# Expert outputs stored by choice and token instead of added into one row per token

**Trace summary.** One profiled execution on the slowest core, in us unless ns is written; L12 is line 12 of the kernel. 1 busy time (PEld: TensorE's weight loads), 2 busy tenths in 40 slices (PEclk: granted clock), 3 DMA queues, 4 the chain that ended last, 5 costly groups with the idle time before them and its releaser, 6 DMA issues.

```text
span 698.9 us, 9263 instructions
## 1 busy us (share of the span) xinstructions
PE 591.3 (85%) x3030; PEld 467.2 (67%) x3030; DVE 419.0 (60%) x663; ACT 301.7 (43%) x496; POOL 188.1 (27%) x211
## 2 busy tenths in 40 slices
PE   4879996999998999999999982699999979889600
PEld 4448875998994576677787861578787767677500
DVE  3438466776019656445554568489888868869311
ACT  5224241313111455445511311378888857568300
POOL 2040222111003000000300012326775546655421
PEclk9989997999999999999999986699999989999955
DMA  9992300332615076033346351867876999973248
GB/s 330 387 339 96 117 4 22 114 127 71 241 58 187 1 251 231 1 123 121 133 199 240 150 186 36 351 228 264 294 237 192 325 348 315 319 196 84 74 143 169
DMA packets 42882, 127.61 MB, mean 183 GB/s; under 512 B 6268, under 2 KB 8844, under 8 KB 36576
## 3 DMA queue, kind: packets, MB, share of 16 engines
q1 hardware_dynamic: 32448, 104.37, 40.2%
q0 software_dynamic: 9408, 22.26, 12.7%
q10 hardware_dynamic: 992, 0.55, 0.3%
HBM read 116.63 MB, written 21.53 MB: 198 GB/s over the span
## 4 chain that ended last, share of the span: by engine, by line
PE 46%; DMA 27%; DVE 11%; POOL 5%; issue 4%; ACT 2%; SPq 1%; POOLq 1%; ACTq 1%; DVEq 0%
DMA moe_rows<-rs,small 12%; DMA moe_rows<-vr,small 10%; PE bank L1358 9%; PE bank L1359 9%; PE bank L1360 9%; PE bank L1529 3%; DMA big<-w_ada 3%; POOL small L609 2%; PE bank L1491 2%; PE bank L1507 2%; PE bank L1474 2%; PE bank L1354 2%; DVE hu L1080 2%; PE bank L1579 1%; PE bank L1493 1%
## 5 line engine op out<-in xcount | busy, mean ns | idle before, releaser
L1358 PE MATMUL bank<-big_r 128*128 128x512 f32 (+1 forms) x264 | 101.5, 384 | 3.3 <-DVE hu_r L950 3.3
L1139 DVE TENSOR_TENSOR big_r<-big,big_r 128x2048 fp32r<-128x2048 f32 x40 | 91.3, 2285 | 6.0 <-ACT big_r L786 6.0
L786 ACT ACTIVATE big_r<-big 128x2048 fp32r (+1 forms) x40 | 76.7, 1919 | 30.8 <-issue 26.9
L1359 PE MATMUL bank<-big_r 128*128 128x512 f32 x200 | 80.2, 401 | 0.0
L1360 PE MATMUL bank<-big_r 128*128 128x512 f32 (+1 forms) x184 | 66.8, 363 | 0.0
L1360 PE MATMUL bank<-big_r,hu_r 128*128 128x512 f32 x160 | 64.4, 402 | 0.0
L1358 PEld LDWEIGHTS bank<-big_r 128*128 128x128 f32 x264 | 54.8, 208 | 10.0 <-issue 3.4
L1359 PEld LDWEIGHTS bank<-big_r 128*128 128x128 f32 x200 | 42.8, 214 | 6.6
L532 POOL TENSOR_TENSOR small<-small 128x8 f32<-128x8 f32 (+1 forms) x15 | 21.5, 1432 | 93.3 <-DVE small L976 59.0
L1360 PEld LDWEIGHTS bank<-big_r,hu_r 128*128 128x128 f32 x160 | 35.2, 220 | 5.7
L807 ACT ACTIVATE hu_r<-hu 128x2048 fp32r (+1 forms) x20 | 38.4, 1922 | 0.0
(11 more groups left out here) (264 smaller groups left out, 1398.0 us busy)
## 6 DMA issues: line engine op xcount, KB each, us to landing
big<-w SPq DMA_DIRECT2D x32, 1024.0 KB
big<-w_ada SPq DMA_DIRECT2D x12, 2048.0 KB, 14.6
hu<-w SPq DMA_DIRECT2D x16, 1024.0 KB
big<-w_in SPq DMA_DIRECT2D x5, 2048.0 KB, 9.7
big<-w_out SPq DMA_DIRECT2D x2, 2048.0 KB, 10.7
moe_rows<-zero SPq DMA_DIRECT2D x1, 2560.0 KB, 27.6
h_rows<-vr SPq DMA_DIRECT2D x5, 512.0 KB, 2.6
big<-moe_rows SPq DMA_DIRECT2D x5, 512.0 KB, 5.4
```

The source lines that it names most:

```text
L786: nc.scalar.activation(w13_hi[p][:, v, :], w13_raw(v, par), ACT.Copy).then_inc(w13_hi_ready, 1)
L1139: V.tensor_tensor(w13_lo[p][:, v, :], w13_raw(v, par), w13_hi[p][:, v, :].bitcast(F32), ALU.subtract).then_inc(w13_lo_ready, 1)
L1358: T.matmul(out, lhs[0], rhs[0], start=start, stop=False)
L1359: T.matmul(out, lhs[0], rhs[1], start=False, stop=False)
```

**Timings so far.**

| | us |
|---|---|
| median of 3 runs (694.55 to 706.58) | 699.14 |
| the profiled execution: its own time | 700.97 |
| the profiled execution: its span | 698.9 |
| PE busy (85% of the span) | 591.3 |
| DVE busy (60%) | 419.0 |
| ACT busy (43%) | 301.7 |
| POOL busy (27%) | 188.1 |

**Computes.**

```
x = x + g1 * (concat([a, sg]) @ w_out)                 # x1
h2 = rms_norm(x, norm2_w) * (1 + sc2) + sh2
s = sigmoid(h2 @ w_router)                             # best group of 4, then the top 2 experts in it
gates = s of the two, divided by their sum
hid = silu(h2 @ w1[e]) * (h2 @ w3[e]) * gate[e]        # D_EXPERT = 256
x = x + g2 * sum over the two experts of (hid @ w2[e])
```

**Patch.** Block outputs go to `slot_out`, which has a row for each choice (first or second expert) and token, so no two stores touch one row: they are plain, wait for no other store, and nothing is zeroed first. ScalarE's copy waits on a semaphore per buffer. The block count is odd instead of even: the loop has one block ahead of its pairs instead of two, and the count is `2*fewer + 3` where it was `2*more + 2`; it is rounded up from the count that the experts need. x1 goes to a scratch tensor and comes back to SBUF before the end; VectorE then adds both choices, multiplies by g2 and adds x1, tile by tile, and SyncE stores plainly, the last tile in halves. Ahead of the loop the matmuls that place the gates run behind the first block's transposes, and rounding of weights and of tokens takes turns. The table of row numbers takes three further small VectorE operations.

```diff
-SHARED = EXPERTS // 2 - 1
+FEWEST, MOST = EXPERTS // 2 - 1, MAX_BLOCKS // 2 - 1
...
-        moe_rows = nc.dram_tensor("moe_rows", (TOK, D), F32, kind="Internal").ap()
+        slot_out = nc.dram_tensor("slot_out", (2 * TOK, D), F32, kind="Internal").ap()
+        x1_rows = nc.dram_tensor("x1_rows", (TOK, D), F32, kind="Internal").ap()
...
# SyncE
-                if (kind, j) == ("in", 4):
-                    sp.wait_ge(zero_ready, 1)
-                    fill = moe_rows.rearrange("(p b) (v n) -> p (b v) n", p=P, n=256)
-                    sp.dma_start(fill, zero[:].unsqueeze(1).to_broadcast((P, fill.shape[1], 256))).then_inc(
-                        rows_zeroed, 16)
...
-                sp.dma_start(tile_rows(y_prompt, y_sample, t), x_sb[:, t, :]).then_inc(x1_out, 16)
+                sp.dma_start(x1_rows[t * P:(t + 1) * P], x_sb[:, t, :]).then_inc(x1_out, 16)
...
-            sp.wait_ge(w13_lo_ready, 4 * more + 4)
+            for t in (4, 0, 1, 2, 3):
+                if t == 0:
+                    sp.wait_ge(w13_lo_ready, sp.value_load(ends_i[0:1, 14:15], min_val=1, max_val=2 * MAX_BLOCKS) + 1)
+                sp.dma_start(x1_back[t], x1_rows[t * P:(t + 1) * P]).then_inc(x1_in, 16)
...
-            sp.wait_ge(y_stored, 32 * more + 32)
+            for p in range(2):
+                sp.wait_ge(y_stored[p], rows_out[p])
             for t in range(TILES):
-                sp.dma_start(y_fin[t], moe_rows[t * P:(t + 1) * P]).then_inc(back_in[t], 16)
-            sp.wait_ge(fin_out, 16 * TILES)
+                for j in range(2):
+                    sp.dma_start(y_in[t][j], slot_out[j * TOK + t * P:j * TOK + (t + 1) * P]).then_inc(back_in[t], 16)
+            for t in range(TILES):
+                if t < TILES - 1:
+                    sp.wait_ge(fin_ready, t + 1)
+                    sp.dma_start(tile_rows(y_prompt, y_sample, t), y_in[t][0]).then_inc(fin_out, 16)
+                    continue
+                for half in range(2):
...
# GpSimd
-                if isinstance(ahead, int):
-                    pool.wait_ge(rows_zeroed, 16)
-                else:
-                    pool.wait_ge(y_stored, 16 * ahead)
-                nc.gpsimd.tensor_copy(row1[p], gidx_up[:, bass.ds(up, 1)]).then_inc(row_ready, 1)
+                nc.gpsimd.tensor_copy(row1[p], sidx_up[:, bass.ds(up, 1)]).then_inc(row_ready, 1)
...
-                nc.gpsimd.indirect_dma_start(out=moe_rows, out_offset=bass.IndirectOffsetOnAxis(ap=row1[p], axis=0),
-                                             in_=y_sb[p], in_offset=None, bounds_check=TOK - 1,
-                                             oob_is_err=False, compute_op=ALU.add).then_inc(y_stored, 16)
+                nc.gpsimd.indirect_dma_start(out=slot_out, out_offset=bass.IndirectOffsetOnAxis(ap=row1[p], axis=0),
+                                             in_=y_sb[p], in_offset=None, bounds_check=2 * TOK - 1,
+                                             oob_is_err=False).then_inc(y_stored[p], 16)
...
-            for t in range(TILES):
-                pool.wait_ge(fin_ready, t + 1)
-                pool.dma_start(tile_rows(y_prompt, y_sample, t), y_fin[t], accum_op=ALU.add).then_inc(fin_out, 16)
...
# ScalarE
-                    act.wait_ge(y_stored, 16 * gone)
+                    act.wait_ge(y_stored[p], 16 * stored)
...
-            for v in range(2):
-                w13_rounded(1, v, 1, *weights)
-            hgT_rounded(0, 0)
-            hgT_rounded(1, 1)
+            for half in range(2):
+                w13_rounded(1, half, 1, *weights)
+                hgT_rounded(half, half)
...
# VectorE
             for t in range(TILES):
-                dve.wait_ge(back_in[t], 16)
-                V.tensor_tensor(y_fin[t], y_fin[t], g2b[:, LAT if t else CTX, :], ALU.mult).then_inc(fin_ready, 1)
+                f = y_in[t][0]
+                dve.wait_ge(back_in[t], 32)
+                link(V.tensor_tensor(f, f, y_in[t][1], ALU.add))
+                if t < TILES - 1:
+                    link(V.tensor_tensor(f, f, g2b[:, LAT if t else CTX, :], ALU.mult))
+                    V.tensor_tensor(f, f, x1_back[t], ALU.add).then_inc(fin_ready, 1)
+                    continue
...
# TensorE
             token_T(0, 0, 1)
+            gate_places()
             token_T(1, 1, 1)
...
-            for p in range(2):
-                pe_block(p, p, 2)
-            with pe.Fori(0, more - 1) as i:
-                for p in range(2):
-                    pe_block(2 * i + 2 + p, p, i + 3)
+            pe_block(0, 0, 2)
+            with pe.Fori(0, fewer) as i:
+                pe_block(2 * i + 1, 1, i + 2)
+                pe_block(2 * i + 2, 0, i + 3)
```

More of the change, by code:

```diff
@@ L102, in build @@
         w13_lo = [big_r[:, a:a + CHUNK].rearrange("p (v n) -> p v n", v=2) for a in (CHUNK, 4 * CHUNK)]
-        g2b = big[:, 0:2 * D].rearrange("p (c n) -> p c n", c=2)
-        y_fin = [big[:, (4 + t) * D:(5 + t) * D] for t in range(TILES)]
+        y_in = [[big[:, (4 + 2 * t + j) * D:(5 + 2 * t + j) * D] for j in range(2)] for t in range(TILES)]
         hu, hu_r = sb_both("hu", NORMS_AT + 3 * D)
@@ L112, in build @@
         bm = hu[:, 0:HEADS * 7 * P].rearrange("p (h v n) -> p h v n", h=HEADS, v=7)
+        g2b = hu[:, 4 * D:6 * D].rearrange("p (c n) -> p c n", c=2)
         bc = hu[:, 0:4 * D].rearrange("p (v c n) -> p v c n", v=2, c=2)
@@ L159, in build @@
         ada_s = sb("ada_s", [P, D])
+        x1_back = [big[:, t * D:(t + 1) * D] for t in range(4)] + [ada_s[:, :]]
         masks = {m: ada_s[:, i * P:(i + 1) * P] for i, m in enumerate(("left", "right", "from", "upto", "both"))}
@@ L179, in build @@
         zero = sb("zero", [P, 256])
-        small = sb("small", [P, 480])
+        small = sb("small", [P, 520])
         at = [0]
@@ L200, in build @@
         rsum = cut(8)
-        tokid = cut(5)
+        rowid = cut(10)
         brt = cut(16)
         slot_u = cut(10, None, U32)
-        last_pairs = cut(2, None, I32)
-        gidx_up = cut(28 + BEHIND, None, U32)
-        gidx = gidx_up[:, BEHIND:]
+        stored_i = cut(2, None, I32)
+        gidx = cut(28, None, U32)
+        sidx_up = cut(28 + BEHIND, None, U32)
+        sidx = sidx_up[:, BEHIND:]
         gslot = cut(28)
@@ L232, in build @@
         ring_in = [sem(f"ring_in{s}") for s in range(RING + 1)]
-        zero_ready, rows_zeroed, bias_ready = sem("zero_ready"), sem("rows_zeroed"), sem("bias_ready")
+        zero_ready, bias_ready = sem("zero_ready"), sem("bias_ready")
         fold_ready, ada1_done, bias_zeroed, rows_ready = [sem(n) for n in (
@@ L267, in build @@
             "hidT_hi_ready", "hidT_lo_ready", "w13_hi_ready", "w13_lo_ready", "w2_hi_ready", "w2_lo_ready")]
-        y_done, y_act, idx_ready, gather_table, row_ready, none_ready = [sem(n) for n in (
-            "y_done", "y_act", "idx_ready", "gather_table", "row_ready", "none_ready")]
-        y_stored, x1_out, g2_in = sem("y_stored"), sem("x1_out"), sem("g2_in")
+        y_done, y_act, idx_ready, gather_table, rows_table, row_ready, none_ready = [sem(n) for n in (
+            "y_done", "y_act", "idx_ready", "gather_table", "rows_table", "row_ready", "none_ready")]
+        y_stored = [sem(f"y_stored{p}") for p in range(2)]
+        x1_out, x1_in, g2_in = sem("x1_out"), sem("x1_in"), sem("g2_in")
         back_in = [sem(f"back_in{t}") for t in range(TILES)]
@@ L381, in build @@
         gates, gate_r = rcut(10), rcut(10)
+        far, rows_f = rcut(28), rcut(28)
         ends = rcut(2 * EXPERTS)
@@ L452, in _ @@
             sp.wait_ge(table_ready, 1)
-            more = sp.value_load(ebi[0:1, 27:28], min_val=SHARED, max_val=MAX_BLOCKS // 2 - 1)
+            rows_out = [sp.value_load(stored_i[0:1, p:p + 1], min_val=16, max_val=16 * MAX_BLOCKS) for p in range(2)]
             for e in range(2, EXPERTS + 1):
@@ L466, in _ @@
                     load2(e - 1, sp.value_load(ends_i[0:1, at_:at_ + 1], min_val=1, max_val=MAX_BLOCKS))
-            sp.wait_ge(w13_lo_ready, 4 * more + 4)
+            for t in (4, 0, 1, 2, 3):
+                if t == 0:
+                    sp.wait_ge(w13_lo_ready, sp.value_load(ends_i[0:1, 14:15], min_val=1, max_val=2 * MAX_BLOCKS) + 1)
+                sp.dma_start(x1_back[t], x1_rows[t * P:(t + 1) * P]).then_inc(x1_in, 16)
+            sp.wait_ge(w2_lo_ready, sp.value_load(ends_i[0:1, EXPERTS + 14:EXPERTS + 15], min_val=1, max_val=MAX_BLOCKS))
             for cnd in range(2):
                 sp.dma_start(g2b[:, cnd, :], ada_rows[5, cnd].partition_broadcast(P)).then_inc(g2_in, 16)
-            sp.wait_ge(y_stored, 32 * more + 32)
+            for p in range(2):
+                sp.wait_ge(y_stored[p], rows_out[p])
             for t in range(TILES):
-                sp.dma_start(y_fin[t], moe_rows[t * P:(t + 1) * P]).then_inc(back_in[t], 16)
-            sp.wait_ge(fin_out, 16 * TILES)
+                for j in range(2):
[6 more added lines that the diff above has]
+                for half in range(2):
```

(158 more changed lines are left out.)

**Forecast.** Waiting adding stores were taken to hold up the expert loop. Without them: first matmul at 445, plus 190 for 19 blocks, is 635; last store landed at 642; plus 27 for the end, 669 us, between 655 and 684.

**Effect.** New time over old: 0.9517, so faster.

The kernel after takes 665.53 us (median of 4 runs, 664.67 to 665.71) against 700.34 us before (4 runs on the same chip): a ratio of 0.9517, 95% interval 0.9471 to 0.9563, so 4.8% faster. The profiled execution took 664.67 us, its span is 662.9.

The account below looks back on a forecast made before the run.

Parts of the forecast that it names:

- The string of adding stores holds up the computation, and plain stores take the waits away.: Expert loop: each adding store waits for the one before, ScalarE's copy waits 15.0 and 4.3 us; plain stores end this.
- TensorE was done near 657 before.: End of the old expert loop: from 448.3 us to near 657, 209 us for 20 blocks, 10.4 us each.
- Block 20 is empty, the odd count drops one.: Expert loop: 19 blocks are needed, so the odd count drops one of the 20.
- The short last store: Old drain of stores: the last adding store takes 2.76 us against 7.51 earlier, taken to show an empty block 20.
- 10.0 us a block, not TensorE's 9.3.: New loop: weights through two buffers and nearly full ScalarE and VectorE keep blocks at 10.0 us; 19 make 190 us.
- Turns of rounding bring the first expert matmul to 445.: Ahead of the loop: alternating rounding lets the first expert matmul start some 3 us earlier, at 445 us.
- 7 us for the last store, 27 us for the end.: After TensorE's end: 6 to 7 us until the last store lands, then 27 us to the end, 24.7 before.
- The zero fill is worth nothing.: Early in the kernel, beside a busy TensorE: dropping the zero fill was claimed to gain nothing.
- The fear that 20 blocks were needed and the odd count would make 21: Expert loop: 21 blocks at 10.4 us give 697 us, no change; within 2% was given 0.07.

**Why the prediction came out right.**

The forecast was 669 us, measured were 665.5. The kernel is faster because its expert outputs no longer go out as stores that both add and wait for one another; with both put back into the new kernel it takes 691.8 us, 26 of the 35 us gained. The rest, 6 to 9 us as the runs of the kernel before vary, is about the size of the empty block that fell away: a block costs 8.9 us in the new kernel (two empty ones more cost 17.7). No run put the old block count back by itself.

- **"The string of adding stores holds up the computation, and plain stores take the waits away."** Right. In the old trace the stores were 22% of the chain of work that ended last; in the new one TensorE is busy without a gap from 480 to 600 us. What the forecast didn't see is that the waiting and the adding cost so much only together. Plain stores that wait take 671.7 us, adding stores that don't wait 672.75: either cure by itself brings about 20 of the 26 us. The likely reason, read from the traces: where stores wait, plain or adding, GpSimd issued one every 10.8 us in the middle of the loop, slower than the 9.4 us that TensorE takes for a block. The plain ones fell behind late (the fourth was issued 4.5 us after ScalarE's copy had begun, the thirteenth 13.4) and closed up at the end, so that TensorE stood idle for 5 us in the middle. The adding ones were 13.0 us behind at the fourth and didn't close up until TensorE was through.
- **"TensorE was done near 657 before."** Too early: its last matmul ended at 660.8. The last wait of ScalarE's copy, 6.2 us, was put down to the store because that came last; for its first 4 us TensorE hadn't finished either. Blocks had thus taken 10.6 us, not 10.4.
- **"Block 20 is empty, the odd count drops one."** Right: 38 transposes of hidden tiles instead of 40. The short last store, 2.76 us against 7.51, was a true sign of it.
- **"10.0 us a block, not TensorE's 9.3."** Too cautious. From the first expert matmul to TensorE's end it is 183.7 us for 19 blocks, 9.67 each, and in the middle 9.4 to 9.6. The stream of weights does run at 370 to 378 GB/s with the DMA engines 98% busy there, but this doesn't reach TensorE. This term, 6 us of the sum, is the mis-sized one.
- **"Turns of rounding bring the first expert matmul to 445."** This step failed: it came at 447.4, after 447.9 before. From VectorE's building of the slot masks (L1236, then L1241) to the first matmul the time did fall, from 18.5 to 16.2 us, but that step itself began 1.8 us later (431.2 after 429.5). The lag arises far ahead of the change. At 46 us the new kernel was 2.6 us behind, and TensorE's granted clock (a mean of its two levels, 1.2 and 2.4 GHz) had been lower: 0.72 against 1.00 from 24 to 30 us, and 0.62 against 0.81 from 38 to 47, where 16 matmuls took 3.61 us instead of 2.36. Why it was lower stays open; in a run with the same instructions up to there (the kernel with two more empty blocks) it was 1.00 in the first of these stretches and 0.62 in the second. That the turns themselves bring 2.3 us is read from the two traces, and no run put the old order back.
- **"7 us for the last store, 27 us for the end."** 5.5 and 26.3 us. The end is 1.6 us longer than with adding DMAs, and it is VectorE's: 18.6 us of operations in a row from 641.9.
- **"The zero fill is worth nothing."** Nearly: with the fill put back at twice its size, together with adding stores, the first expert matmul came 1.2 us later where those didn't wait for one another, and 2.4 where they did. TensorE's granted clock from 30 to 38 us was 0.71 in both, and 1.00 before and after the change, so what is due to the clock and what to the fill itself isn't told apart.

The two wrong times, 2.4 us too early at the start and 6 us too long in the loop, went opposite ways, and part of the hit is owed to that. Another part: the sum runs along the trace, where the new kernel's span ends at 662.9, so it was 6 us too long; the measured time is some 2 us above the span. The fear that 20 blocks were needed and the odd count would make 21 didn't come true.

The Trainium skill, "DMA: Bandwidth & Descriptors", section "Rules for kernel authors", says why the old stores had to wait: an accumulating DMA reads its destination and writes it later, and a write that lands between is lost. Giving every choice and token a row of its own removes the reason for the wait as well as the add. No run here shows a lost addition.

**What to carry to other kernels.**

Where several results go to one row, a row for each, added up once at the end, can replace a string of read-and-add stores: here the end became 1.6 us longer, and the stores that neither add nor wait brought 26 us. A string of stores that is slower than the engine which should bound the loop costs little while its lag finds room in the buffers. Here two strings ran at 10.8 us a store against 9.4 us a block. The one that reached its full lag at the thirteenth store and closed up at the end cost 6 us, though the waits fill its profile (37.7 us). The one that reached it at the fourth store and kept it cost 26. So follow the distance from the copy to the issue of its store, block by block; a median over the loop hides it (6.4 us to land, where the middle of the loop took 10.8 from issue to issue). When two faults lie in one string, mending either may bring most of the gain, so what each is worth depends on which is taken first.

**What the hardware showed beside that.**

GpSimd is held up by VectorE. Of the kernel after, GpSimd's and VectorE's operations in one stretch (start us, us, with operands):

```profile
509.83 2.01 POOL L620 COPY small<-small 128x1 uint32 x1 [0.84 <-ACT rs L848]
...
512.65 2.67 POOL L623 DMA_INDIRECT slot_out<-rs,small  x1 [0.54 <-issue]
...
632.46 0.18 POOL L620 COPY small<-small 128x1 uint32 x1 [3.04 <-ACT rs L848]
```

```profile
509.51 2.29 DVE L1144 TENSOR_TENSOR big_r<-big,big_r 128x2048 fp32r<-128x2048 f32 x1
...
512.13 2.29 DVE L1291 TENSOR_TENSOR cc_r<-hu,hu_r 128x2048 fp32r<-128x2048 f32 x1
```

A copy of one element a partition ends at 511.84, 0.04 us after VectorE's operation; behind the loop, beside an idle VectorE, it takes 0.18 us. The issue of an indirect DMA takes 2.67 us where it runs into such an operation and 1.0 us otherwise. The Trainium skill, "SBUF — State Buffer", section "Who interferes with whom", says that a VectorE instruction with two SBUF inputs contends with a GpSimd instruction that reads SBUF; the trace agrees, with 2.0 against 0.18 us. GpSimd's time from a landing to the next issue, in the kernel whose plain stores wait, follows such a copy: 1.2 us where it took 0.18, 2.8 us where it took 1.77.

TensorE's granted clock was also lower behind waits. In the kernel before TensorE was busy 6.45 of the 10 us from 560 us on; the granted clock was 0.89 there and 0.77 in the next 10 us, a mix of the two levels, 1.2 and 2.4 GHz. In the kernel after it was 1.00 from 480 to 600 us.
